# Attention scores of four heads at a time in five PSUM banks, the value products in the projections' banks, and new instruction orders

**Profile.** The page is one execution under the profiler, slowest core; times in us unless marked ns, Lnnn a source line. Parts: engine busy times, 40 slices in busy tenths (PEclk is TensorE's granted clock), DMA queues, the critical chain, the costliest instruction groups (busy, mean ns, idle before and its releaser), DMA issues.

```text
span 915.7 us, 33984 instructions; the slowest of 8 cores (902.7 to 915.7 us)
## 1 busy us (share of the span) xinstructions
PE 870.8 (95%) x12992; PEld 619.7 (68%) x12992; DVE 654.1 (71%) x1268; ACT 588.1 (64%) x1177; POOL 243.2 (27%) x434
## 2 busy tenths in 40 slices
PE   4797999999999999999899999999999999999995
PEld 2686566676776777677565677767777776777851
DVE  3577787577777676788566887777767778678765
ACT  5676677666666766667645676676666666676663
POOL 1000243322323433213432222222222132222134
PEclk8999999999999999999998999999999999999998
DMA  8999967667867997778788666767776666699554
GB/s 270 320 302 267 262 112 136 116 125 137 137 126 124 122 154 140 125 135 144 104 124 135 127 126 134 147 108 121 112 123 133 101 105 127 137 164 157 103 88 135
DMA packets 271296, 134.23 MB, mean 147 GB/s; under 512 B 249376, under 2 KB 257824, under 8 KB 267936
## 3 DMA queue, kind: packets, MB, share of 16 engines
q1 hardware_dynamic: 261776, 125.69, 67.8%
q0 software_dynamic: 9360, 6.36, 6.5%
HBM read 57.22 MB, written 19.94 MB: 84 GB/s over the span
## 4 chain that ended last, share of the span: by engine, by line
PE 74%; DMA 14%; DVE 4%; issue 3%; ACT 2%; SPq 1%; POOL 1%; DVEq 0%; ACTq 0%; POOLq 0%
PE bk L444 29%; PE bk L540 11%; PE bk L439 9%; PE bk L530 6%; PE bk L527 6%; PE scores L479 4%; PE pv L507 4%; DMA Wg<-wa 3%; PE bk L550 3%; DMA Wout<-wa 2%; PE scores L487 2%; DMA PT<-Pe 2%; DMA yaT<-yb 2%; DMA late<-late 2%; DVE nm L868 1%
## 5 line engine op out<-in xcount | busy, mean ns | idle before, releaser
L444 PE MATMUL bk<-xsT,Win 128*128 128x128 bf16 x6336 | 381.2, 220 | 4.5 <-ACT Win L600 1.7
L444 PEld LDWEIGHTS bk<-xsT,Win 128*128 128x128 bf16 x6336 | 359.9, 98 | 16.9 <-issue 5.7
L676 ACT ACTIVATE Pe<-scores,nm 128x640 bf16<-128x640 f32 (+4 forms) x264 | 199.3, 758 | 112.6 <-DVE nm L868 107.5
L868 DVE TENSOR_REDUCE nm<-scores 128x1 f32<-128x640 f32 (+4 forms) x264 | 198.4, 777 | 44.9 <-PE scores L487 43.1
L540 PE MATMUL bk<-Wg,late 128*128 128x512 bf16 x528 | 127.6, 387 | 4.8 <-DMA late<-late 4.5
L439 PE MATMUL bk<-Win,xsT 128*128 128x512 bf16 x528 | 124.1, 379 | 1.5 <-DVE Win L764 1.4
L1040 POOL TENSOR_TENSOR xr<-xr,gt 128x512 f32<-128x512 f32 x64 | 83.1, 1301 | 89.0 <-DVE gt L920 88.5
L989 POOL TENSOR_TENSOR st<-st,cst 128x1 f32<-128x1 f32 x98 | 20.6, 210 | 272.9 <-ACT late L682 125.3
L540 PEld LDWEIGHTS bk<-Wg,late 128*128 128x128 bf16 x528 | 49.9, 99 | 59.8 <-issue 10.4
L439 PEld LDWEIGHTS bk<-Win,xsT 128*128 128x128 bf16 x528 | 48.6, 98 | 52.3 <-issue 2.2
L900 DVE SCALAR_TENSOR_TENSOR xr<-bk,st,xr 128x512 f32<-128x512 f32 x66 | 49.2, 747 | 42.2 <-PE bk L530 41.9
(11 more groups left out here) (131 smaller groups left out, 1095.8 us busy)
## 6 DMA issues: line engine op xcount, KB each, us to landing
xr<-xa SPq DMA_DIRECT2D x33, 512.0 KB, 4.6
ya<-xr SPq DMA_DIRECT2D x32, 512.0 KB, 3.3
Wg<-wa SPq DMA_DIRECT2D x8, 1024.0 KB, 11.7
Wout<-wa SPq DMA_DIRECT2D x6, 1024.0 KB, 9.8
KC<-wa SPq DMA_DIRECT2D x6, 1024.0 KB, 9.9
VC<-wa SPq DMA_DIRECT2D x5, 1024.0 KB, 10.4
PT<-Pe SPq DMA_TRANSPOSE x132, 3.9
pT<-pa POOLq DMA_DIRECT2D x33, 64.0 KB, 3.5
```

Source lines behind the costliest of these rows:

```text
L444: i = T_.matmul(bank[:, 128 * j:128 * j + 128], lhsT=Win[:, d, f:f + 128], rhs=X[:, d, :], start=(d == 0), stop=(d == 7), skip_group_check ...
L676: S_.activation(out=Pe[:, j % 2, lo // 128:5, e, :], in_=scores_ps[:, e, lo:640].rearrange("p (b k) -> p b k", k=128), func=AF.Exp, bias=n ...
L868: V_.tensor_reduce(out=nm[:, n % 2, h:h + 1], in_=scores_ps[:, e, keys_from(n):640], axis=mybir.AxisListType.X, op=ALU.max, negate=True).t ...
```

**Timings so far.**

| what | before |
|---|---|
| time, median of 3 runs | 916.62 us (916.62 to 917.33) |
| profiled execution: its time, span of the slowest core | 916.78 us, 915.7 us |
| spans of the eight cores | 902.7 to 915.7 us |
| granted TensorE clock of the cores, mean | 0.985 to 0.991 |
| TensorE matmuls busy | 870.8 us (95%), 12992 instructions |
| VectorE busy | 654.1 us (71%) |
| ScalarE busy | 588.1 us (64%) |
| GpSimd busy | 243.2 us (27%) |
| share of TensorE in the chain that ended last | 74% |

**Task.**

```python
def band_attention(q, k, v, rel, valid, rel_bias):
    bias = rel_bias[:, jnp.clip(rel, -REL_CLIP, REL_CLIP) + REL_CLIP]
    s = jnp.einsum('...qhd,...khd->...hqk', q, k).astype(jnp.float32) * (HEAD_DIM ** -0.5)
    s = s + bias.astype(jnp.float32)
    ...
    pr = jax.nn.softmax(s, axis=-1).astype(v.dtype)
    return jnp.einsum('...hqk,...khd->...qhd', pr, v)

def prompt_layer(...):
    xn = rmsnorm(x, norm_in)
    h, bg, cg, zc, q, k, v, za = project_in(xn, w_in)          # 1024 -> 8 x 512
    u = cg * h
    yc = bg * short_conv(u_ext, conv_w, S) * jax.nn.silu(zc)   # 3 taps
    ...
    ya = band_attention(qc, k_band, v_band, rel, valid, rel_bias).reshape(B, S, D_ATT)
    ya = ya * jax.nn.silu(za)
    ...
    x = x + merge_out(yc, ya, norm_conv, norm_att, w_out)      # rms of both, 1024 -> 1024
    x = per_layer_embed(x, p, ple_norm, w_ple_gate, w_ple_proj) # x + sigmoid(rms(x) @ Wg) * (p @ Wp)
```

**Modification.** The scores of four heads are computed in one unit, in five banks: each head has 640 columns in a row, in the order of heads 0, 2, 1, 3 of the four, and a matmul is cut where it would cross a bank (columns of 512). Heads 2 and 1 of the four share the third bank, and a semaphore (`s_odd`) has TensorE wait for head 1's last matmul there before head 2's first; VectorE takes the maxima of the last two heads only after the exponentials of the first two. The products of four heads are one unit, in one of the three banks that the projections use, as two more turns a tile; VectorE scales each four heads out of it in an operation of its own (`yv`), where one operation scaled all eight before. The orders of all engines are new. The rest of the diff is counts of semaphores.

```diff
--- before.py
+++ after.py
 PE_ORDER = order("""
...
-    V_18.2 V_18.3 Pz_19 Pq_20 g_17 S_19.1 p_17 Pk_20 g_17.1 p_17.1 S_19.2 V_19 Ph_20 wo_18 S_19.3 wo_18.1 V_19.1 st_19 Pc_20 Pa_20 S_20 Pb_20 Pv_20
+    st_19 Pa_20 S_20 Pv_20 V_19.1 Pb_20 g_18 Pz_20 p_18 Ph_21 S_20.1 g_18.1 p_18.1 Pq_21 wo_19 V_20 wo_19.1 Pc_21 Pk_21
...
-TURNED = ("P", "st", "wo", "g", "p")
+TURNED = ("P", "V", "st", "wo", "g", "p")
+SHARED = [(n, g) for what, n, g in PE_ORDER if what == "S" and (n == SAMPLE or ordinal(n) > 2)]
 TURNS = [unit for unit in PE_ORDER if unit[0] in TURNED]
...
+def place_in_scores(h):
+
+    return 2 * (h % 2) + h // 2 % 2
+
+
 def key_pieces(n):
 
     out = []
     for b in range(keys_from(n) // 128, 5):
         r = ((ordinal(n) - 4 + b) % RING) * 128
-        if out and out[-1][0] + out[-1][1] == 128 * b and out[-1][2] + out[-1][1] == r and 128 * b != 512:
+        if out and out[-1][0] + out[-1][1] == 128 * b and out[-1][2] + out[-1][1] == r:
             out[-1][1] += 128
         else:
             out.append([128 * b, 128, r])
...
-        scores_ps = es.enter_context(nc.psum_tensor("scores", [128, 2, 1024], F32))
-        pv_ps = es.enter_context(nc.psum_tensor("pv", [128, 512], F32))
+        scores_ps = es.enter_context(nc.psum_tensor("scores", [128, 2560], F32))
+        score_rows = scores_ps[:].rearrange("p (h k) -> p h k", k=640)
         banks = [es.enter_context(nc.psum_tensor(f"bk{i}", [128, 512], F32)) for i in range(3)]
...
+            elif what == "V":
+                PE.wait_ge(s_pvd, 2 * n + j + 1)
...
-            def scores(n, j):
+            def scores(n, g):
 
                 PE.wait_ge(s_q, n + 1)
                 PE.wait_ge(s_k, n + 1)
-                PE.wait_ge(s_exp, 2 * (4 * n + j))
+                PE.wait_ge(s_exp, 8 * n + 4 * g)
                 if n in (0, SAMPLE, SAMPLE + 1):
                     PE.wait_ge(s_mask, {0: 1, SAMPLE: 2, SAMPLE + 1: 3}[n])
                 if n == 0:
                     PE.wait_ge(s_tab2, 3)
                     PE.wait_ge(s_g32, 3)
-                Q = QT[:, n % XT, j, :]
...
+                own = 128 * slot(n)
+                begun = set()
+                shares = keys_from(n) < 256
+                last_odd = []
+
+                def add(p, rows, h, a, b, lhsT, rhs, stop=False):
+
+                    at, e = 640 * place_in_scores(h), h % 2
+                    cuts = [a] + [x for x in range(a + 1, b) if (at + x) % 512 == 0] + [b]
+                    for lo, hi in zip(cuts, cuts[1:]):
+                        bank = (at + lo) // 512
+                        if bank == 2 and h % 4 == 2 and shares and last_odd:
+                            last_odd.pop().then_inc(s_odd, 1)
+                            PE.wait_ge(s_odd, 1 + SHARED.index((n, g)))
+                        i = T_.matmul(scores_ps[p:p + rows, at + lo:at + hi], lhsT=lhsT, rhs=rhs(lo, hi), start=(bank, p) not in begun, stop=stop, skip_group_check=True, tile_position=(64 * e, p))
+                        begun.add((bank, p))
+                        if bank == 2 and h % 4 == 1:
+                            last_odd[:] = [i]
+                    return i
+
...
+                for j in (2 * g, 2 * g + 1):
+                    Q = QT[:, n % XT, j, :]
+                    rows = [slice(64 * e, 64 * e + 64) for e in range(2)]
...
+                    else:
+                        for c0, width, r in key_pieces(n):
+                            for p, lo, hi in CHUNKS:
+                                a, b = max(c0, lo), min(c0 + width, hi)
+                                for e in range(2):
+                                    add(p, 64, 2 * j + e, a, b, Q[rows[e], p:p + 64], lambda x, y: KT[rows[e], j, r + x - c0:r + y - c0])
+                        for w in range(2):
+                            for p, a, b in ((0, 384, 512), (64, 512, 640), (0, 512, 576), (64, 448, 512)):
+                                for e in range(2):
+                                    if a >= keys_from(n):
+                                        i = add(p, 64, 2 * j + e, a, b, both[rows[e]], lambda x, y: T[rows[e], j, w, x - 384 - p:y - 384 - p], stop=(w == 1))
                 i.then_inc(s_S, 1)
 
-            def products(n, j):
-                PE.wait_ge(s_PT[j % 2], 16 * ((4 * n + j) // 2 + 1))
+            def products(n, g):
+                wait_turn(("V", n, g))
+                bank = bank_of(("V", n, g))
                 PE.wait_ge(s_v, n + 1)
-                PE.wait_ge(s_pvd, n)
...
+                    for i in range(2):
+                        PE.wait_ge(s_cv[i], 64 * (g + 1))
+                for j in (2 * g, 2 * g + 1):
+                    PE.wait_ge(s_PT[j % 2], 16 * (2 * n + g + 1))
+                    for e in range(2):
+                        c, o = 128 * j + 64 * e, 128 * (j % 2) + 64 * e
...
+                        else:
+                            b0 = keys_from(n) // 128
+                            for b in range(b0, 5):
+                                i = T_.matmul(bank[:, o:o + 64], lhsT=PT[:, j % 2, b, e, :], rhs=V[:, (ordinal(n) - 4 + b) % RING, c:c + 64],
+                                              start=(b == b0), stop=(b == 4), skip_group_check=True)
                 i.then_inc(s_PV, 1)
...
                 ACT.wait_ge(s_max, 8 * n + h + 1)
-                S_.activation(out=Pe[:, j % 2, lo // 128:5, e, :], in_=scores_ps[:, e, lo:640].rearrange("p (b k) -> p b k", k=128), func=AF.Exp, bias=nm[:, n % 2, h:h + 1],
+                if n >= 2:
+                    ACT.wait_ge(s_pvd, 2 * (n - 2) + h // 4 + 1)
+                S_.activation(out=Pe[:, j % 2, lo // 128:5, e, :], in_=score_rows[:, place_in_scores(h), lo:640].rearrange("p (b k) -> p b k", k=128), func=AF.Exp, bias=nm[:, n % 2, h:h + 1],
                               accum_out=su[:, n % 2, h:h + 1]).then_inc(s_exp, 1)
...
             def row_max(n, h):
-                j, e = h // 2, h % 2
-                DVE.wait_ge(s_S, 4 * n + j + 1)
+                DVE.wait_ge(s_S, 2 * n + h // 4 + 1)
                 DVE.wait_ge(s_exp, 8 * n + h - 16)
-                V_.tensor_reduce(out=nm[:, n % 2, h:h + 1], in_=scores_ps[:, e, keys_from(n):640], axis=mybir.AxisListType.X, op=ALU.max, negate=True).then_inc(s_max, 1)
-
-            def attention_out(n):
-
-                DVE.wait_ge(s_exp, 8 * n + 8)
-                V_.reciprocal(out=su[:, n % 2, :], in_=su[:, n % 2, :]).then_inc(s_rc, 1)
-                DVE.wait_ge(s_PV, 4 * n + 4)
-                DVE.wait_ge(s_a, n + 1)
-                DVE.wait_ge(s_rc, n + 1)
+                if h % 4 > 1:
+
+                    DVE.wait_ge(s_exp, 8 * n + h - h % 4 + 2)
+                V_.tensor_reduce(out=nm[:, n % 2, h:h + 1], in_=score_rows[:, place_in_scores(h), keys_from(n):640], axis=mybir.AxisListType.X, op=ALU.max, negate=True).then_inc(s_max, 1)
+
+            def attention_scale(n, g):
+
+                half, four = slice(256 * g, 256 * g + 256), slice(4 * g, 4 * g + 4)
+                DVE.wait_ge(s_exp, 8 * n + 4 * g + 4)
+                V_.reciprocal(out=su[:, n % 2, four], in_=su[:, n % 2, four]).then_inc(s_rc, 1)
+                DVE.wait_ge(s_PV, 2 * n + g + 1)
+                DVE.wait_ge(s_rc, 2 * n + g + 1)
                 DVE.wait_ge(s_ys, n - 1)
                 DVE.wait_ge(s_sqa, n)
                 heads = lambda a: a.rearrange("p (h f) -> p h f", f=64)
-                V_.tensor_tensor(out=heads(y32[:, n % 2]), in0=heads(pv_ps[:]), in1=su[:, n % 2].unsqueeze(2).to_broadcast([128, 8, 64]), op=ALU.mult).then_inc(s_pvd, 1)
-                DVE.wait_ge(s_pvd, n + 1)
+                V_.tensor_tensor(out=heads(y32[:, n % 2, half]), in0=heads(bank_of(("V", n, g))[:, 0:256]), in1=su[:, n % 2, four].unsqueeze(2).to_broadcast([128, 4, 64]), op=ALU.mult).then_inc(s_pvd, 1)
+
+            def attention_out(n):
+
+                DVE.wait_ge(s_pvd, 2 * n + 2)
+                DVE.wait_ge(s_a, n + 1)
                 V_.tensor_tensor(out=y32[:, n % 2], in0=y32[:, n % 2], in1=zas[:, n % 2], op=ALU.mult).then_inc(s_y32, 1)
...
```

More of the change, by code:

```diff
@@ new lines @@
+    Ph_19 S_18.1 Pq_19 Pz_18 g_16 wo_17 p_16 wo_17.1 g_16.1 p_16.1 V_18 Pc_19 st_18 Pa_19 S_19 Ph_20 V_18.1 Pb_19 Pv_19 Pz_19 g_17 g_17.1 p_17 p_17.1 S_19.1 wo_18 wo_18.1 V_19 Pc_20 Pk_20 Pq_20
+    st_19 Pa_20 S_20 Pv_20 V_19.1 Pb_20 g_18 Pz_20 p_18 Ph_21 S_20.1 g_18.1 p_18.1 Pq_21 wo_19 V_20 wo_19.1 Pc_21 Pk_21 Pa_21 S_21 st_20 Pv_21 V_20.1 Pb_21 g_19 Pz_21 p_19 Ph_22 S_21.1 g_19.1
+    p_19.1 Pq_22 wo_20 V_21 wo_20.1 Pc_22 Pk_22 Pa_22 S_22 st_21 Pv_22 V_21.1 Pb_22 g_20 Pz_22 p_20 Ph_23 S_22.1 g_20.1 p_20.1 Pq_23 wo_21 V_22 wo_21.1 Pc_23 Pk_23 Pa_23 S_23 st_22 Pv_23 V_22.1
@@ new lines @@
+    e_12.6 sqf_10 sqx_14 e_12.7 sqm_11 sqc_12 k_13 scm_11 scx_14 a_13 e_13 e_13.1 sqa_12 e_13.2 h_14 t_11 e_13.3 t_11.1 q_14 e_13.4 z_13 e_13.5 e_13.6 sqx_15 sqc_13 e_13.7 sqm_12 k_14 scx_15
```

(62 more changed lines are left out.)

222 lines of the change are left out of this document (75 added, 147 removed).

**Predicted.** It took TensorE to bound the steady part; from 916.6 us, switches saved, added instructions and the self-wait gave -8 + 4 + 2 = -2 us, and the new order perhaps a microsecond more: 914 us, from 904 to 924 us.

**Outcome.** New time over old: 1.0096, so slower.

The changed kernel takes 929.0 us (median of 4 runs, 925.09 to 929.87) where the kernel before takes 916.96 us beside it: recorded ratio 1.0096, 95% interval 1.0053 to 1.0139; the two medians alone give 1.013. It is 12 us slower by the medians. The eight cores' spans end 10.1 us later in the mean of all runs (920.3 us in 4 runs, 918.8 to 922.0; 910.2 us in 12 runs of the kernel before). In all times of this document executions in which one die ran at a lower clock are left out.

What follows compares the result with a forecast made beforehand.

Steps and rivals of the forecast that it cites:

- TensorE bounds the steady part: From 500 to 800 us TensorE is busy all of each 100 us; orders and buffers win nothing, only shorter TensorE work.
- Two more turns a tile in the three banks: In the three shared banks: the two more turns have other work to hide behind; no cost was put in the sum.
- The new order may win a microsecond of the idle stretches: TensorE's idle stretches (22.7 us in first 100 us, 6.6 us at 400 to 500, 11.2 us in last 36): a microsecond won.
- Joining two units of scores saves a switch of 0.12 us: Scores units on TensorE: joining saves one switch of some 0.12 us twice a tile, 66 x 0.12 = 8 us.
- Two more instructions a pair of heads: Scores matmuls, as heads cross banks at different places: two more instructions a pair, 132 x 2 x 15 ns = 4 us lost.
- TensorE's wait on its own earlier matmul: In joined scores units, after sixteen bias matmuls: 62 waits of TensorE on itself, 0.03 us each, 2 us lost.
- The strongest way to the other side: Products or a projection behind them wait 0.2 us a tile for VectorE's scaling; each self-wait costs 0.1 us: 925 us.

**Why the prediction was wrong.**

It gave 914 us (904 to 924) and "faster"; the kernel takes 929.0 us, 12 us more than before. Outright: the change made TensorE's own work some 6 us shorter, gave that back by an eviction placed too late for a bank that the products now use (6.8 us in twelve tiles of the slowest core), and idles 7.4 us longer in the end. Point by point:

- **TensorE bounds the steady part, so only its own work can be shortened.** Right for the kernel before (100 us busy in each 100 us from 500 to 800 us), and the weak point all the same: from "nothing to win by orders and banks" it did not follow that nothing can be lost by them.
- **Two more turns a tile in the three banks "have other work to hide behind".** This step failed, and it is the main cause in the steady part. The products wait for the bank of `a`, one of the eight projections, whose tanh stands behind two scalings of 1.1 us each in ScalarE's order: in one tile 0.47 us (2.20 us from the start of the projection ahead of them to theirs, where 1.73 us is regular), in the nine tiles from 500 to 800 us 0.42 to 0.64 us. TensorE's idle time from 200 to 850 us rose from 7.4 to 15.1 us on the slowest core, 4.9 us of it in these waits. With that tanh moved one place ahead in 13 tiles and nothing else changed, the wait went and a tile fell from 26.21 to 25.65 us (25.82 us before). How narrow three banks are with 17 turns was seen with the old orders carried over to the new units: 988 us, with a 2.01 us wait of a projection in each of ten tiles.
- **"The new order may win a microsecond of the idle stretches."** The end is one of these stretches, and it went the other way; this step failed too. TensorE's idle time behind 850 us rose from 11.2 to 18.6 us on the slowest core, 11.5 to 18.9 us in the mean of the cores. Last scores to last products went from 7.2 to 12.3 us, and from there to the end from 33.7 to 38.7 us. An order with ScalarE's square of the last attention output ahead of another tile's scaling made the end 2.6 us shorter in the traces. A further order of the tail was slower, with TensorE waiting for the last four heads' exponentials. With the old orders carried over to the new units TensorE was idle for 11.2 us from the last scores to the end, where it was 11.1 us before and 17.9 us in the changed kernel. So the four-head units do not force the longer idle time; the new orders brought it, and which of their places did, beyond the one above, is open. TensorE was slower all along in that run, so it does not show what the old end would be worth at full pace.
- **Joining two units of scores saves a switch of 0.12 us, 8 us in all.** Right in kind, mis-sized. A joined unit takes 0.97 to 1.17 us by where the tile's keys lie in their ring, 1.09 us in the mean, as long as two of 0.55 us; what is saved is the entry, 0.09 us (a projection takes 1.82 us to a scores unit and 1.73 us to another unit), 66 x 0.09 = 6 us. With the bank wait removed, the tile is 0.17 us shorter than before, 5.6 us over 33 tiles by estimate. The Trainium skill, "TensorEngine Tiling (Array Packing)", Key Properties, says that a change of tiling mode drains TensorE; the 0.09 us at each entry are in keeping with that.
- **Two more instructions a pair of heads, 4 us.** Wrong: the cuts at banks replace the fixed cut at column 512, and the program has 8 matmuls more in all (13000 against 12992).
- **TensorE's wait on its own earlier matmul costs 0.03 us.** Not settled. Units are 1.14 to 1.17 us long at the four ring positions where that wait stands right behind a long matmul of the same quadrant, and 0.97 us at the two where other matmuls stand between. With the matmuls of the shared bank that follow the wait put last all came to 1.12 us, but that also left two quadrants to work alone, so its price by itself is open. The Trainium skill, "TensorEngine Tiling (Array Packing)", Gotcha 1: PSUM Pressure, says that different row tiles can't access one PSUM bank at the same time, the reason for this wait; no run here left it out.
- **The strongest way to the other side** was products waiting 0.2 us a tile for VectorE's scaling, and 0.1 us for each wait on itself: 925 us. The place was right and the releaser was not: the products wait for VectorE's emptying of the bank of `a`, which comes late behind ScalarE's tanh, 0.42 to 0.64 us in about a dozen tiles. The longer end was not in it at all, so that its 925 us lies near 929.0 is in part luck.

With the two places of the orders corrected (the tanh in 13 tiles, and the square and an output projection in the tail) the loss in the mean of the cores fell from 10.1 to 3.6 us. The rest lies mostly in the end, where TensorE was still idle 16.9 us behind 860 us (11.3 us before, mean of the cores). No run had the five-bank scores without the products' new turns, or the other way round, so what each costs or saves by itself is known only from the terms above.

**What to carry to other kernels.**

When a unit moves from a bank of its own into a rotation, write down for each of its turns who empties the bank three turns back, and where that operation stands in its engine's order; an engine that is busy 64% of the time can still be late by half a microsecond at that one point. A steady part that is 100% busy can't gain from a new order but can lose by it, so a gain of 0.2 us a tile has to be weighed against one late eviction. Look at the end by itself: the same larger units left TensorE idle for 11.2 us behind the last scores with one set of orders and for 17.9 us with another.

**What was not expected of the hardware.**

- Matmuls on different quadrants don't start in the program's order. At the scores of the running streams before the change the eight 512-column matmuls start within 0.05 us of each other (from 437.34 us), and their 32-column followers, which stand between them in the program, from 0.23 us later (437.57 us): the follower in one quadrant didn't hold back the next quadrant's long matmul.
- In the joined scores units, at four of the six ring positions, 0.12 to 0.18 us pass without a start of a matmul where TensorE waits for its own earlier one, though that one started 0.4 us before; where other quadrants' matmuls stand ahead of the wait there is no such hole (1.17 and 0.97 us for the same columns). Whether the wait makes it, or two long matmuls in a row in one quadrant, isn't shown.
- The end's clock: gate products take 1.89 us at a granted clock of 1.00 (at 893 us), and 3.39 and 3.57 us at a granted clock of 0.51 and 0.50, the lower level of 1.2 GHz. The first of these comes after TensorE's waits of 1.70 and 0.51 us with one short unit between them, the second after a wait of 5.63 us. The granted clock of the last 49 us is 0.85, of the last 36 us before the change 0.90.
- The eight cores of one execution end up to 13 us apart with the same program, and which core is last changes (core 6 last at 915.7 us before, first at 915.5 us after). With the tail's order altered alone, the tail was 2.6 us shorter in the mean of the cores, and the time of the slowest core did not fall (929.3 us beside 929.0 us).
